# A two-layer mixture-of-experts stage: earlier weight loads, routing joined to the norm, another order of blocks, output in column halves

**Trace summary.** The page is one execution under the profiler, slowest core; times in us unless marked ns, Lnnn a source line. Parts: engine busy times, 40 slices in busy tenths (PEclk is TensorE's granted clock), DMA queues, the critical chain, the costliest instruction groups (busy, mean ns, idle before and its releaser), DMA issues. The chain is left out here.

```text
span 3166.1 us, 36578 instructions
## 1 busy us (share of the span) xinstructions
PE 2819.5 (89%) x13980; PEld 1796.4 (57%) x13980; DVE 1482.2 (47%) x2937; ACT 644.5 (20%) x1350; POOL 159.7 (5%) x171
## 2 busy tenths in 40 slices
PE   6989779999989998989896989789799878998897
PEld 4877557788838887858653433233387534332242
DVE  4567465657635675456434223132544623232234
ACT  3111455445521110011232000000103421000000
POOL 0000021222100000000100000000000000000000
PEclk8899989999999999999797999899899988999899
DMA  6111147663022222221005999998322028999996
GB/s 242 54 40 61 59 168 258 241 230 118 28 80 80 87 86 73 87 68 67 27 14 228 375 420 385 418 419 342 145 90 71 7 117 336 419 419 383 420 367 250
DMA packets 112200, 615.87 MB, mean 195 GB/s; under 512 B 12864, under 2 KB 13328, under 8 KB 62096
## 3 DMA queue, kind: packets, MB, share of 16 engines
q1 hardware_dynamic: 101456, 576.67, 47.0%
q0 software_dynamic: 9408, 32.54, 2.9%
q10 hardware_dynamic: 1152, 4.19, 0.3%
HBM read 604.84 MB, written 8.51 MB: 194 GB/s over the span
## 5 line engine op out<-in xcount | busy, mean ns | idle before, releaser
L2866 PE MATMUL bank<-arena 128*32 128x512 f32 (+2 forms) x2048 | 440.6, 618 | 35.6 <-DMA arena<-in_w 33.2
L453 PE MATMUL bank<-arena 128*128 128x256 f32 x1776 | 412.1, 386 | 31.5 <-DVE arena L506 11.9
L453 PEld LDWEIGHTS bank<-arena 128*128 128x128 f32 x1776 | 340.6, 193 | 99.1 <-issue 35.6
L2866 PEld LDWEIGHTS bank<-arena 128*32 128x32 f32 (+2 forms) x2048 | 151.4, 137 | 297.1 <-issue 293.9
L2890 PE MATMUL bank<-arena 128*32 128x512 f32 (+2 forms) x1024 | 239.1, 700 | 52.8 <-DMA arena<-in_w 52.8
L2904 PE MATMUL bank<-arena 128*128 128x512 f32 x480 | 237.3, 619 | 8.4 <-DVE arena L3031 4.9
L248 PE MATMUL bank<-arena 128*128 128x512 f32 (+1 forms) x608 | 218.1, 518 | 14.8 <-DVE arena L665 13.9
L2996 DVE SCALAR_TENSOR_TENSOR arena<-bank,arena 128x512 f32<-128x512 f32 x240 | 180.1, 751 | 55.2 <-PE bank L2904 42.5
L2890 PEld LDWEIGHTS bank<-arena 128*32 128x32 f32 (+2 forms) x1024 | 80.2, 148 | 209.0 <-issue 209.0
L248 PEld LDWEIGHTS bank<-arena 128*128 128x128 f32 x608 | 119.7, 198 | 110.4 <-issue 101.5
L2904 PEld LDWEIGHTS bank<-arena 128*128 128x128 f32 x480 | 75.1, 188 | 168.6 <-DVE arena L2996 125.7
(11 more groups left out here) (451 smaller groups left out, 4111.0 us busy)
## 6 DMA issues: line engine op xcount, KB each, us to landing
arena<-in_w SPq DMA_DIRECT2D x384, 1024.0 KB, 20.6
arena<-in_dense SPq DMA_DIRECT2D x308, 512.0 KB, 4.5
arena<-core_rows POOLq DMA_DIRECT2D x48, 256.0 KB, 6.4
arena<-in_xT SPq DMA_DIRECT2D x2, 2048.0 KB, 12.6
token_rows<-arena ACTq DMA_DIRECT2D x8, 512.0 KB, 12.6
gdn_gate<-arena POOLq DMA_DIRECT2D x8, 256.0 KB, 2.7
arena<-gdn_gate SPq DMA_DIRECT2D x1, 2048.0 KB, 8.4
arena<-band_bias POOLq DMA_DIRECT2D x2, 1024.0 KB, 6.1
```

Of the source, the lines that this page charges most:

```text
L453: mm = pe.matmul(out, w[:, k, :], x[:, k, :], start=(k == 0), stop=(k == K1 - 1))
L2866: mm = pe.matmul(self.bank[2 + t][part, :], xT[i % 2][:, 2 * q + k, part], w[j][:, k, t, :], start=(q == 0 and k == 0), stop=(q == 3 and k ...
```

**Starting point.**

| what | before |
| --- | --- |
| median of 3 runs | 3175.17 us (3168.21 to 3175.97) |
| profiled execution, its time | 3168.01 us |
| profiled execution, its span | 3166.1 us |
| TensorE matmul busy | 2819.5 us (89%) |
| VectorE busy | 1482.2 us (47%) |
| ScalarE busy | 644.5 us (20%) |
| matmuls of the experts' hidden layer (L2866) | 440.6 us |
| matmuls of the experts' output layer (L2890) | 239.1 us |
| matmuls that scatter (L2904) | 237.3 us |
| expert weight loads | 384 of 1024.0 KB |
| HBM read | 604.84 MB |

**Task.**

```python
for layer in range(DEPTH_2):
    ...
    x = x + gate1 * y                                   # y: mixer, projected out
    h = _rms(x, norm2_w[layer]) * (1 + scale2) + shift2
    x = x + gate2 * _hier_moe(h, ...)

def _hier_moe(h, w_group, b_group, w_expert, b_expert, w1, w3, w2):
    ...
    g_logits = (xt @ w_group) + b_group                 # 4 groups
    g_sel = jnp.argmax(g_logits, axis=-1)
    e_logits = ((xt @ w_expert) + b_expert).reshape(N, 4, 8)
    e_in = e_logits of the chosen group
    top_v, top_i = lax.top_k(e_in, 2)
    gate = p_g * softmax(top_v)
    # for each (token, expert) pair:
    y = (jax.nn.silu(xr @ w1[e]) * (xr @ w3[e])) @ w2[e]
    # out[token] += gate * y
```

**Change tried.**

- The router's weights and the first weight parts (6 in layer 0, 10 in layer 1) are loaded during the mixer's output projection; the ring's slots get an order for each layer.
- The stage that applies the norm is merged into the experts' stage, and the logits start feature block by feature block.
- Block 0's rows are not gathered: they come from a matmul with a one-hot matrix. SyncE no longer waits for the gathers of blocks 0 and 1 before it loads block 2.
- The order of the blocks is another, with the four-expert ("q") blocks spread; the last block's hidden parts are loaded behind the output parts of the block before.
- w2's parts are column halves, not row halves; the last block's output, its scatter and its adds go half by half.
- In layer 0 the next norm's squares and sums follow the last adds, where a stage of their own did it; in layer 1 each 256 KB feature block of x is stored when its last add is done.

```diff
-KINDS = "wwqppwpwqqpwwpq"
+KINDS = "wwqpwpqwpwqwppq"
+MOE_ORDER = [[8, 9, 10, 11, 12, 2, 7, 0, 1, 3, 4, 5, 6, 13], list(range(MOE_RING))]
+MOE_EARLY = [6, 10]
...
+    def early_experts(self, sp, layer):
+
+
+        sp.dma_start(self.router(), self.ins["w_route"][layer].rearrange("p (k m) -> p k m", k=KD)).then_inc(self.router_loaded, 16)
+        for n in range(MOE_EARLY[layer]):
+            if n < 4 * FIXED:
+                src = self.ins["w13"][layer, n // 4, :, n % 4 * MOE_SLOT:(n % 4 + 1) * MOE_SLOT]
+            else:
+                src = self.ins["w2"][layer, 0, :, (n - 4 * FIXED) * MOE_SLOT:(n - 4 * FIXED + 1) * MOE_SLOT]
+            sp.dma_start(self.expert_slot(layer, n), src).then_inc(self.expert_loaded[n], 16)
+
+    def project_out(self, name, layer, w0, src, gate, gain, scale, norms=None):
...
                 self.load_until(sp, w0 + KD, ahead=0)
+                self.early_experts(sp, layer)
...
         def tensor_steps(pe):
-            pe.wait_ge(s["w"], 16)
+            pe.wait_ge(self.router_loaded, 16 * (layer + 1))
             for k in range(KD):
+                pe.wait_ge(ready, k + 1)
...
             pe.wait_ge(s["early"], 1)
-            for j in range(FIXED):
+            for k in range(KD):
                 for b in range(4):
-                    mm = pe.matmul(early_toks[:, j:j + 1], A[:, 4 * j + b, :], early_own[:, j, b:b + 1],
+                    mm = pe.matmul(self.bank[k // 4][:, k % 4 * P:(k % 4 + 1) * P], rows[:, b, k * P:(k + 1) * P], A[:, b, :],
+                                   start=(b == 0), stop=(b == 3))
+            mm.then_inc(first_turned, 1)
...
                     if i == FIXED:
                         sp.wait_ge(self.order_ready, 1)
-                        for n in range(FIXED):
-                            sp.wait_ge(x_in[n], x_in_before[n] + 16)
...
-                for i in range(N):
+                for i in range(1, N):
                     b = seq[i][0]
...
-                def output(i):
+                def output(i, halves=(0, 1)):
...
-                    for q in range(2):
-                        w = [slot_in(pe, first2[i] + q * len(parts) + j).rearrange("p (k n) -> p k n", k=2)
+                    for t in halves:
+                        w = [slot_in(pe, first2[i] + t * len(parts) + j).rearrange("p (k n) -> p k n", k=4)
                              for j in range(len(parts))]
...
+                aturn(N - 2)
+                scattered(N - 3)
+                output(N - 2)
+                scattered(N - 2)
+                hidden(N - 1, [0, 1, 2, 3])
+                any_spare = spares(pe)
                 aturn(N - 1)
-                scattered(N - 2)
-                output(N - 1)
-                scattered(N - 1)
+                output(N - 1, [0])
+                scattered(N - 1, [0])
+                if layer == 0:
+                    norm_totals(pe, range(4))
+                output(N - 1, [1])
+                scattered(N - 1, [1])
+                if layer == 0:
+                    norm_totals(pe, range(4, KD))
...
+                if layer == 1:
+                    out = self.out.rearrange("p (k t) -> p k t", k=KD)
+                    for k in range(KD):
+                        sp.wait_ge(s["added"], KD * (N - 1) + k + 1)
+                        sp.dma_start(out[:, k, :], self.x[:, k, :]).then_inc(self.output_stored, 16)
...
         else:
-            p.norm_stats("odd1", h)
             p.odd_mixer()
...
-        p.apply(name + "2", (h, p.x, L, p.norm_r[0], p.mod["g1"], mod[:, 24:32]))
-        p.experts(layer, mod[:, 40:48])
+        p.experts(layer, (h, p.x, L, p.norm_r[0], p.mod["g1"], mod[:, 24:32]), mod[:, 40:48])
```

More of the change, by code:

```diff
@@ L46 @@
 MOE_SLOT = 2048
+MOE_ORDER = [[8, 9, 10, 11, 12, 2, 7, 0, 1, 3, 4, 5, 6, 13], list(range(MOE_RING))]
+MOE_EARLY = [6, 10]
+assert KINDS[:FIXED] == "ww" and max(MOE_EARLY) <= 4 * FIXED + 2
 NEG = -30000.0
@@ L155, in __init__ @@
         self.output_stored = nc.alloc_semaphore("output_stored")
+        self.expert_loaded = [nc.alloc_semaphore(f"expert_loaded{i}") for i in range(MOE_RING)]
+        self.router_loaded = nc.alloc_semaphore("router_loaded")
         total = 0
@@ L1740, in project_all, with expert_slot, router @@
         self.release_past()
-    def project_out(self, name, w0, src, gate, gain, scale, norms=None):
+    def expert_slot(self, layer, n):
+        at = self.free0 + 8192 + MOE_SLOT * MOE_ORDER[layer][n % MOE_RING]
+        return self.cols(at, MOE_SLOT)
+    def router(self):
+        return self.view(self.free0 + 4096, KD, HALF)
+    def early_experts(self, sp, layer):
[7 more added lines that the diff above has]
+    def project_out(self, name, layer, w0, src, gate, gain, scale, norms=None):
         nc = self.nc
@@ L2538, in route @@
         small = self.bank[5]
-        logits, ranks, counts = small[:, 0:144], small[:, 160:288], small[:, 288:320]
+        logits, ranks, counts = small[:, 0:144], small[:, 160:288], self.bank[6][:, 0:32]
         toks, early_toks = small[:, 320:320 + BLOCKS], self.bank[4][:, 0:FIXED]
@@ L2564, in tensor_steps @@
             pe.wait_ge(s["oh"], 1)
[L2565 to L2568, removed]
+            pe.matmul(ranks, self.C("stri"), oh12, start=True, stop=False, skip_group_check=True)
+            for a in range(3):
+                mm = pe.matmul(ranks[:, 32 * a + 32:P], self.C("ones"), oh12[:, a:a + 1, :].to_broadcast([P, 3 - a, 32]),
+                               start=False, stop=(a == 2), skip_group_check=True)
+            mm.then_inc(s["rank"], 1)
+            pe.wait_ge(s["kept"], 8)
             for b in range(4):
@@ L2640, in vector_steps @@
             cn, o2, e2 = (x.rearrange("p a b -> p (a b)") for x in (cnt, ov, oe))
[L2641 to L2646, removed]
+            do(dve.scalar_tensor_tensor(early_rank.rearrange("p (e b) o -> p e (b o)", b=4), rk[:, :, 0:FIXED].rearrange("p b e -> p e b"),
+                                        1.0, oh12[:, :, 0:FIXED].rearrange("p b e -> p e b"), ALU.add, ALU.mult))
+            for j in range(FIXED):
+                mine = slice(4 * j, 4 * j + 4)
+                dve.scalar_tensor_tensor(A[:, mine, :], c3("iota", 4), 1.0, wide(early_rank[:, mine, :], P), ALU.add, ALU.is_equal
+                                         ).then_inc(s["early"], 1)
+            dve.wait_ge(s["rank"], 2)
             do(dve.tensor_copy(cn, c2))
@@ L2723, in vector_steps, with experts @@
             dve.tensor_copy(self.slot_tok, toks).then_inc(s["slots"], 1)
-        return sync_steps, tensor_steps, place_steps, scalar_steps, vector_steps
-    def experts(self, layer, gate):
+        return tensor_steps, place_steps, scalar_steps, vector_steps
+    def experts(self, layer, job, gate):
         nc = self.nc
-        route_sync, route_tensor, place_tensor, route_scalar, route_vector = self.route(layer)
+        route_tensor, place_tensor, route_scalar, route_vector = self.route(layer)
+        scaled, ready = self.sem("moe_norm_scaled"), self.sem("moe_norm_ready")
         f = self.free0
-        ring = self.view(f + 8192, MOE_RING, MOE_SLOT)
         assert f + 8192 + MOE_RING * MOE_SLOT <= self.total - 128
@@ L2754, in experts @@
         first13, first2, n = [0] * N, [0] * N, 0
[L2755 to L2758, removed]
+        for i in range(N - 1):
+            first13[i] = n
+            n += 4 * len(seq[i][1])
             if i >= 1:
@@ L2761, in experts @@
                 n += 2 * len(seq[i - 1][1])
+        first2[N - 2] = n
+        first13[N - 1] = first2[N - 2] + 2 * len(seq[N - 2][1])
+        first2[N - 1] = first13[N - 1] + 4 * len(seq[N - 1][1])
         end13 = [first13[i] + 4 * len(seq[i][1]) for i in range(N)]
         end2 = [first2[i] + 2 * len(seq[i][1]) for i in range(N)]
+        half2 = [first2[i] + len(seq[i][1]) for i in range(N)]
         s = {n: self.sem("moe_" + n) for n in ["turned", "kept0", "kept1", "used", "silu", "a", "aturned", "akept",
                                                "yk0", "yk1", "spread", "scatter", "summed", "added"]}
-        loaded = [self.sem(f"moe_slot_loaded{i}") for i in range(MOE_RING)]
+        loads = 6 * NE
+        loaded_before = [layer * ((loads - r + MOE_RING - 1) // MOE_RING) for r in range(MOE_RING)]
         x_in = [self.software_sem(f"moe_rows_gathered{i}") for i in range(2)]
-        x_in_before = [16 * layer * evens, 16 * layer * odds]
-        nth = lambda i: 16 * (i // 2 + 1)
+        x_in_before = [16 * layer * (evens - 1), 16 * layer * odds]
+        nth = lambda i: 16 * ((i + 1) // 2)
         spare_sync, spare_gpsimd, spare_tensor, spare_scalar, spare_vector = self.spare_blocks(layer, gate)
@@ L2776, in slot_in, with norm_squares, norm_totals @@
         def slot_in(eng, n):
-            eng.wait_ge(loaded[n % MOE_RING], 16 * (n // MOE_RING + 1))
-            return ring[:, n % MOE_RING, :]
+            r = n % MOE_RING
+            eng.wait_ge(self.expert_loaded[r], 16 * (loaded_before[r] + n // MOE_RING + 1))
```

(133 more changed lines are left out.)

70 lines of the change are left out of this document (26 added, 44 removed).

**Estimate beforehand.** The prediction took the weight stream, at 420 GB/s, to bound the expert stages. Layer 1's 12, 22 and 15 us make about 49, layer 0 about 45: 94 us off 3175 gives 3081 us, range 3045 to 3122.

**After the run.** The kernel now needs 2.5% less time.

The changed kernel took 3091.96 us (median of 4 runs, 3087.26 to 3094.0) beside 3175.57 us for the kernel before (3168.21 to 3177.84): a ratio of 0.9745, 95% interval 0.9732 to 0.9758.

The account below looks back on a forecast made before the run.

Parts of the forecast that it names:

- The restart of the weight stream behind the order of the experts: Start of each expert stage: order about 5 us earlier, near 2614 us, no wait for gathers behind it; 12 us won.
- The loss inside the stream: Expert stage's weight stream: about 35 us lost to ring-slot waits; with spread q blocks only some 10; 22 us won.
- The tail: End of layer 1: halved last output and stores at the adds leave some 15 us behind the last load; 15 us won.
- the early loads themselves free little: Start of the expert stages: loading weights early gains little, for the stream must still wait for the order.
- The way to the other side: Last block's new place and one-hot rows put TensorE in series at both ends: 10 us lost, 3186 us; slower, chance 0.03.

**Why the prediction was right, and which term was too large.**

The main cause of the gain is the new order of the blocks, which spreads the four-expert blocks over the stage. A block takes TensorE about 30 us whatever its kind (in the kernel before, 30.0 us from one hidden part to the next around a one-expert block and 30.8 us around a four-expert block), but a four-expert block has 24 MB of weights (about 60 us at 420 GB/s), a one-expert block 6 MB (15 us), and the ring between them holds 14 MB. Two four-expert blocks in a row let TensorE wait, and a run of lighter blocks fills the ring, so that the DMA engines stand still; that time of a stream which bounds the stage does not come back. Windows of the kernel before show it in layer 1 (PE busy first, then the other engines, the granted clock, DMA share, GB/s): the DMA share falls to 0.79 and 0.77 behind light blocks, while TensorE is full, and TensorE is busy for little more than half of the time at the pair of four-expert blocks.

```profile
2860.00:2880.00 20.00, 20.00 (x128) 6.65 (x124) 10.01 (x14) 1.20 (x2) 0.94 (x1) 1.00 0.79 321
...
2900.00:2920.00 20.00, 11.95 (x88) 4.14 (x84) 3.28 (x5) 0.60 (x1) 0.94 (x1) 0.84 1.02 420
2920.00:2940.00 20.00, 10.26 (x64) 2.48 (x59) 0.69 (x1) 0.60 (x1) 0.00 (x0) 0.76 1.02 421
...
3080.00:3100.00 20.00, 20.00 (x91) 6.90 (x93) 9.17 (x13) 0.60 (x1) 0.00 (x0) 1.00 0.77 312
```

With the new order alone, the kernel before went to 0.9866 of its time, 43 us less, and the weight streams of the two layers from 502 and 501 us to 482 and 482. With the old order put back, the changed kernel lost 58 of the 81 us that it gains by the ratio (0.9928 against 0.9745).

The forecast of 94 us, against 83.6 measured, was a sum of three terms, and they can be checked one by one in the traces. It gave layer 1 49 us, where the profiled executions gain 39, and layer 0 45 us, where they gain 44; layer 1 has nearly the whole miss, and in layer 0 a term that was too large and one that was too small cancel, which was luck.

- The restart of the weight stream behind the order of the experts, 12 us a layer: right in size, 49 to 38 us and 50 to 38 us behind the start of the norm, but partly by luck. The forecast put the old restart of layer 1 at 2626 us, where the DMA engines move again only from 2632 us, and the new one some 31 us behind the start of the norm, where it came at 38: both were 6 to 7 us too early. Overlapping the logits with the norm did give 8 us at their start, but the order came only 2.4 us earlier, not 5, because TensorE makes block 0's rows (the matmul with a one-hot matrix) ahead of block 1's token numbers and VectorE waits 6.75 us for those. The larger part came from SyncE, which no longer waits for two gathers behind the order: its first load came 12 us after the order, and comes 3 us after it now. With the token numbers made first, the order came 6.7 us earlier and the run was about 6 to 10 us shorter.
- The loss inside the stream, 22 us a layer from spreading the heavy blocks: this was the step that was mis-sized. The spread itself was sized well, 20 and 19 us when it was tried alone. But in the whole change the stream became only 14 and 11 us shorter. The forecast counted 35 us of layer 1's stream as lost, from the restart that it had put too early, where 501 us against 471 for the bytes leave 30; and it held that only some 10 us would stay lost (25 us between the two, of which it took 22), with the last block in its new place too, where 490 us leave 19. That new place, behind the output and scatter of the block before, keeps the ring full for longer and costs the stream 6 to 7 us a layer: 488 and 490 us, where the same kernel with the last block in its old place has 482 and 483.
- The tail, from the last weight part to the next norm or to the end, 15 us in layer 1 and about 11 in layer 0: right in size in layer 1 (32 to 17 us), too small in layer 0 (39 to 20 us), and for another reason in both. The forecast gave it to the halved output and the stores at the adds. With the last block's output, scatter and store whole, the tails were 25 us each, so these are only 8 us of layer 1's gain and 5 of layer 0's. With the last block in its old place the tails were 9 us longer in layer 1 and 11 in layer 0, so the new place, which the forecast had as a risk, gives at least as much; it pays for that with the 6 to 7 us in the stream, and the net is small, 5 us for the whole kernel and within the intervals. The parts need not add (in layer 1 they come to 17 of 15 us). If they do in layer 0, some 3 of its 19 us are left for the next norm's sums, which no longer have a stage of their own; that was not run by itself.

That the early loads themselves free little was right: without them the kernel took 0.9733 of the time before, with them 0.9745, with intervals that overlap. Ten loads are all that may go ahead of the order, and they fit, if only just, into the time until the order stands, whether or not they start earlier.

The way to the other side, with TensorE's chain in series at both ends, exists in a small form: at the end it is the 6 to 7 us that the last block's place costs the stream with the new order, and at the start the 6.7 us by which the one-hot rows delay the order. With the old order it is large. There the streams of the changed kernel are 521 and 519 us, longer than before, which eats most of what restart and tail gain; the DMA engines stand still for 17 us while TensorE works at what now stands ahead of the last block. That this is all due to the last block's place is argued from those windows, for the old order was not run with the last block in its old place. The parts do not add: the order alone gives 43 us, all the rest on the old order 23 us, both together 81 by the ratios.

The terms inside the stages sum to 44 us in layer 0 and 39 us in layer 1 in the profiled executions; about 3 us were lost outside of them, and the runs do not say to what. In the eight profiled executions the start of layer 0's norm alone varies from 1680.6 to 1686.4 us, so this can be scatter between runs.

The full rate itself, 415 to 421 GB/s in the 20 us windows of layer 1 without a dip, bounds what is left. The Trainium skill, in "DMA: Bandwidth & Descriptors", section "Bandwidth", lists 425 GB/s for a 16 MB transfer issued by GpSimd and a fabric ceiling of 435 GB/s; the 1 MB loads that SyncE issues here come close to the first. Layer 1's bytes behind the restart (182 loads of 1 MB and 13 gathers of 0.5 MB, 198 MB) take 471 us at 420 GB/s, and the stream now takes 490.

**What to carry to other kernels.**

Where weights stream through a ring into blocks that need the same compute time but different amounts of data, order the blocks so that the running difference between load time and compute time stays within the ring; read it from windows in which the DMA share falls below full while the compute engine is full. Ask of every early load what the stream waits for next: loads that end before that point anyway gain nothing by starting sooner. And measure a part both alone and undone: here the two differ by 15 us for the order (43 and 58), it seems because another part, the last block's place, needs the new order to be harmless.

**What the runs showed of the hardware that was not expected.**

Here a short wait cost more than itself. With the last block's output, scatter and store whole, TensorE waited 4.19 us for the weights of the output's second half, and then took 5.34 us for 32 matmuls at a granted clock of 0.66 (a mean over a stretch that is partly at 1.2 and partly at 2.4 GHz). In the changed kernel the scatter of the first half stands in that gap; the clock stayed at 1.00, its level of 2.4 GHz, and the same 32 matmuls took 3.65 us. The Trainium skill, in "TensorE: Matmul & The Clock Gate", section "Part 1: The HAM clock gate (the "warmup" mystery)", says that throttled is the default state and activity releases it, and these two rows agree. The changed kernel still pays at the first half of the last output, where nothing stands in the gap: a wait of 4.18 us, then 6.33 us for 32 matmuls at a clock of 0.53. The windows of the changed kernel for both halves:

```profile
3061.00:3067.00 6.00, 5.87 (x32) 1.61 (x32) 0.00 (x0) 0.00 (x0) 0.00 (x0) 0.53 1.01 419
...
3068.00:3072.00 4.00, 3.71 (x8) 1.27 (x8) 2.10 (x3) 0.20 (x1) 0.00 (x0) 1.00 0.44 171
3072.00:3076.00 4.00, 3.80 (x33) 0.93 (x32) 0.96 (x3) 0.00 (x0) 0.00 (x0) 1.00 0.52 191
```
